# First transfers in halves, a four-tile bias product, and a new order in the prompt attention

### What is the reference?

```python
def _compress(kv, w1, pe, w2):
    ...
    for m in range(span):
        sl = slice(m * CMP_STRIDE, (m + 1) * CMP_STRIDE)
        a = jnp.einsum('bnjkgd,jkdh->bnkgh', ch, w1[sl]) + jnp.einsum('jkd,jkdh->kh', pe[sl], w1[sl])[:, None, :]
        pre = pre + a[:, m:m + n_cmp]
    comp = jnp.einsum('bnkgh,khd->bnkgd', jax.nn.gelu(pre), w2)
```

### What was edited?

The first gather and `w1` come in two halves each, and the steps of sequence 0 wait for the half they use. The loads of `x` are put behind the first two blocks of `w_ada`. The position bias, before sixteen matmuls with two output partitions, now goes to four column tiles of 32 at once, with a padded operand, and a selection matmul adds the four. All six `w_ada` blocks stand among the later steps (at n = 10, 11, 15, 16, 21, 22; before, two ahead of step 8 and four at 13, 14, 15, 16), and what follows from them moves eight steps or so later. In the prompt attention, ScalarE takes one more of the late key copies and VectorE copies one a turn later; the wait for the late copies stands ahead of the values of the first turn and no longer ahead of its scores; and the query tiles come as 3, 0, 2, 1 and 1, 2, 0, 3 in place of 3, 2, 1, 0 and 0, 1, 2, 3.

```diff
+        pe_wide = at("pe_wide", [P, 2 * JP, SLOT], R_HT + 11264)
...
-        ADA_AT = {JP + 5: 2, JP + 6: 3, JP + 7: 4, 2 * JP: 5}
-        ADA_TURN = 2 * JP + 2
+        ADA_AT = {JP + 2: 0, JP + 3: 1, JP + 7: 2, 2 * JP: 3, 2 * JP + 5: 4, 2 * JP + 6: 5}
+        ADA_TURN = 3 * JP
...
-        KT = [(0, 2), (G, 3), (2, 4), (4, 5), (1, 6), (5, 7)]
+        KT = [(0, 2, 0), (G, 3, 1), (2, 4, 0), (4, 5, 0), (1, 6, 0), (5, 7, 1)]
+        T_ORDER = ((3, 0, 2, 1), (1, 2, 0, 3))
...
-                for k in range(NT):
-                    t = k if m % (R // 2) else NT - 1 - k
+                for t in T_ORDER[m % (R // 2)]:
...
-            gather_cache(0)
+            halves = quad_i[:, 0, 0:2]
+            for half in range(2):
+                own_step.done(pool.tensor_scalar(halves[:, half:half + 1], stride_f[:, 0:1], 2.0, float(half), ALU.mult, ALU.add))
+            for half in range(2):
+                pool.indirect_dma_start(
+                    out=caches[0][:, half * ST // 2:(half + 1) * ST // 2].rearrange("p j c -> p (j c)"), out_offset=None,
+                    in_=half_rows, in_offset=bass.IndirectOffsetOnAxis(ap=halves[:, half:half + 1], axis=0),
+                ).then_inc((cache_in[0], half_in)[half], 16)
             pool.wait_ge(cache_in[0], 16)
+            pool.wait_ge(half_in, 16)
             gather_cache(1)
...
-                if b == 3:
+                if b == 4:
                     pool.wait_ge(rstd_made, 1)
...
-            for j in range(2):
-                for k in range(2):
-                    sp.dma_start(w1[j * d:(j + 1) * d, :, k, :], w1_rows[j, k]).then_inc(phi_in, 16)
+            for part in range(2):
+                for m in range(2):
+                    some = slice(m * JP + part * JP // 2, m * JP + (part + 1) * JP // 2)
+                    for j in range(2):
+                        for k in range(2):
+                            sp.dma_start(w1[j * d:(j + 1) * d, some, k, :], w1_rows[j, k][:, some]).then_inc(phi_in[part], 16)
...
                 for c in range(2 * JP):
-                    last = pe.matmul(ps[0:2, 3, 0:2 * HID], vec_t[:, pe0 + c:pe0 + 2 * JP + c + 1:2 * JP],
-                                     w1[:, c].rearrange("p k h -> p (k h)"), start=(c == 0), stop=(c == 2 * JP - 1))
+                    q = c % 4
+                    last = pe.matmul(ps[q * SLOT:(q + 1) * SLOT, 3, 0:2 * HID], pe_wide[:, c, :],
+                                     w1[:, c].rearrange("p k h -> p (k h)"), start=(c < 4), stop=(c >= 2 * JP - 4))
...
             pe.wait_ge(cs_made, 1)
-            for n in range(2):
-                ada_block(n)
...
+                if n == JP // 2:
+                    pe.wait_ge(half_in, 16)
...
+                    pe.wait_ge(phi_in[s // (JP // 2)], 16 * 8)
...
-                if n == 3:
-                    pe.wait_ge(kt_made[1], 3)
                 if 1 <= n < NU:
                     score(n)
...
+                if n == 3:
+                    pe.wait_ge(kt_made[0], 4)
+                    pe.wait_ge(kt_made[1], 2)
                 if 3 <= n < NU + 3:
                     value(n - 3)
...
-                if n == 0:
-                    copy_keys(act, act.copy, 3)
+                if n < 2:
+                    copy_keys(act, act.copy, 3 + n)
...
-                if n == 1:
-                    copy_keys(dve, dve.tensor_copy, 4)
+                if n == 2:
                     copy_keys(dve, dve.tensor_copy, 5)
```

More of the change, by code:

```diff
@@ L87, in program @@
     cmp_rows = cache_cmp_kv.rearrange("l n (s j) k g d -> (l n s) (j k g d)", j=ST)
+    half_rows = cache_cmp_kv.rearrange("l n (s j) k g d -> (l n s) (j k g d)", j=ST // 2)
     slc_rows = cache_slc_kv.rearrange("l n (s j) k g d -> (l n s) (j k g d)", j=4)
@@ L189, in program @@
         x_sq = at("x_sq", [P, D], R_HT + 11264)
-        pe_rows_sum = at("pe_rows_sum", [2, 2 * HID], R_KV + 4608)
+        pe_rows_sum = at("pe_rows_sum", [P, 2 * HID], R_KV + 4608)
+        pe_wide = at("pe_wide", [P, 2 * JP, SLOT], R_HT + 11264)
         wcols = [at(f"wcols{u}", [P, KC, 512], R_W + u * KC * 512 * 4) for u in range(2)]
@@ L356, in program @@
         assert z_solid[DB - 1] == [NZ - 1]
-        KT = [(0, 2), (G, 3), (2, 4), (4, 5), (1, 6), (5, 7)]
+        KT = [(0, 2, 0), (G, 3, 1), (2, 4, 0), (4, 5, 0), (1, 6, 0), (5, 7, 1)]
         assert G == 3 and len(KT) == 2 * G
         MH = H // 2
+        T_ORDER = ((3, 0, 2, 1), (1, 2, 0, 3))
+        assert NT == 4 and R == 4
         units = []
@@ L381, in program @@
         vec_in = sem("vec_in")
-        phi_in = sem("phi_in")
+        phi_in = [sem(f"phi_in{u}") for u in range(2)]
+        half_in = sem("half_in")
         dve_own = sem("dve_own")
@@ L647, in _ @@
                 m, k = divmod(j, NT)
-                t = k if m % (R // 2) else NT - 1 - k
+                t = T_ORDER[m % (R // 2)][k]
                 rows = nsa[:, t, m * P:(m + 1) * P]
@@ L692, in _ @@
                 vec_load(vec[r + k * 2 * JP:r + (k + 1) * 2 * JP, :].rearrange("c (j d) -> c j d", j=2), pe_rows[k])
-            sp.dma_start(x_rows[:, 0:NT, :], x_prompt[0].rearrange("(t p) c -> p t c", p=P)).then_inc(x_in, 16)
-            sp.dma_start(x_rows[0:NS, NT, :], x_sample.rearrange("b t c -> (b t) c")).then_inc(x_in, 16)
             sp.wait_ge(ident_made, 1)
@@ L711, in _ @@
                 sp.dma_start(wcols[n % 2][:, :, 0:width], src.rearrange("(c p) n -> p c n", p=P)).then_inc(wcols_in[n % 2], 16)
+                if n == 1:
+                    sp.dma_start(x_rows[:, 0:NT, :], x_prompt[0].rearrange("(t p) c -> p t c", p=P)).then_inc(x_in, 16)
+                    sp.dma_start(x_rows[0:NS, NT, :], x_sample.rearrange("b t c -> (b t) c")).then_inc(x_in, 16)
                 if n - n_ada == 2:
@@ L819, in turn_vectors @@
                 pe.wait_ge(vec_made, 1)
-                pe0 = 5 * KC
                 for c in range(2 * JP):
-                    last = pe.matmul(ps[0:2, 3, 0:2 * HID], vec_t[:, pe0 + c:pe0 + 2 * JP + c + 1:2 * JP],
-                                     w1[:, c].rearrange("p k h -> p (k h)"), start=(c == 0), stop=(c == 2 * JP - 1))
+                    q = c % 4
+                    last = pe.matmul(ps[q * SLOT:(q + 1) * SLOT, 3, 0:2 * HID], pe_wide[:, c, :],
+                                     w1[:, c].rearrange("p k h -> p (k h)"), start=(c < 4), stop=(c >= 2 * JP - 4))
                 last.then_inc(pe_sum, 1)
@@ L829, in turn_pe_bias @@
                 for k in range(2):
-                    last = pe.transpose(ps[:, 3, 2 * HID + 2 * k:2 * HID + 2 * k + 2], pe_rows_sum[:, k * HID:(k + 1) * HID],
-                                        ident[0:2, 0:2])
+                    last = pe.matmul(ps[:, 3, 2 * HID + 2 * k:2 * HID + 2 * k + 2], pe_rows_sum[:, k * HID:(k + 1) * HID],
+                                     sel_ada[:, 0:2], start=True, stop=True)
                 last.then_inc(pe_sum, 1)
@@ L837, in ada_block @@
                 if n >= 2:
-                    pe.wait_ge(comp_k_out, 2)
-                    pe.wait_ge(comp_v_out, 2)
+                    pe.wait_ge(comp_k_out, 2 if n < 4 else 3)
+                    pe.wait_ge(comp_v_out, 2 if n < 4 else 3)
                     pe.wait_ge(ada_copied, n - 1)
@@ L849, in turn_ada @@
                 pe.wait_ge(ada_copied, n_ada)
+                pe.wait_ge(comp_k_out, 3)
+                pe.wait_ge(comp_v_out, 3)
                 for c in range(part * KC, (part + 1) * KC):
@@ L911, in _ @@
             pe.wait_ge(ident_made, 1)
-            pe.wait_ge(phi_in, 16 * 4)
             for n in range(JP):
@@ L1179, in _ @@
             pe.wait_ge(job_out[1], count[1])
-            for x, bank in KT:
+            for x, bank, _ in KT:
                 s, g = divmod(x, G)
@@ L1464, in copy_keys @@
         def copy_keys(eng, copy, k):
-            x, bank = KT[k]
+            x, bank, e = KT[k]
             s, g = divmod(x, G)
@@ L1471, in copy_keys @@
             copy(kT[0:d, s, g, :], ps[0:d, bank, :])
-            copy(kT[d:P, s, g, :], ps[0:d, bank, :]).then_inc(kt_made[x % 2], 1)
+            copy(kT[d:P, s, g, :], ps[0:d, bank, :]).then_inc(kt_made[e], 1)
         def copy_prompt_pairs(eng, s):
@@ L1523, in _ @@
             copy_sums(0)
-            for n in range(2):
-                copy_ada(n)
             act.wait_ge(sumsq_made, 1)
-            act.wait_ge(x_in, 32)
             def norm_step(s):
+                if s == 0:
+                    act.wait_ge(x_in, 32)
                 if s <= NT:
@@ L1551, in _ @@
                     copy_values(b - 1)
-                if b == 1:
+                if b == 2:
                     norm_step(s)
@@ L1731, in _ @@
             dve.memset(sumsq[:], 1.0).then_inc(sumsq_made, 1)
+            dve.memset(pe_wide[:], 0.0)
             own_step.done(dve.memset(cs_wide[:], 0.0))
@@ L1771, in add_sums @@
                    .then_inc(sums_made, 1)
-            dve.wait_ge(phi_in, 16 * 4)
             for n in range(JP):
+                dve.wait_ge(phi_in[n // (JP // 2)], 16 * 8)
```

(11 more changed lines are left out.)

### Where does the old version spend its time?

The page is one execution under the profiler, slowest core; times in us unless marked ns, Lnnn a source line. Parts: engine busy times, 40 slices in busy tenths (PEclk is TensorE's granted clock), DMA queues, the critical chain, the costliest instruction groups (busy, mean ns, idle before and its releaser), DMA issues.

```text
span 804.5 us, 15333 instructions
## 1 busy us (share of the span) xinstructions
PE 735.1 (91%) x6221; PEld 534.0 (66%) x6221; DVE 417.6 (52%) x920; ACT 295.5 (37%) x794; POOL 110.5 (14%) x178
## 2 busy tenths in 40 slices
PE   0889999999998999999978899999999999998995
PEld 0857699999985778855545565666766677664441
DVE  0746568888873143203374576666444444443544
ACT  0327344444441011100155556563333333562411
POOL 2300160000000000000088202112112121000000
PEclk9999999999999999999999899999999999979998
DMA  9995934444000311220066710002176767332121
GB/s 247 335 347 213 403 139 157 157 158 157 1 1 1 97 40 53 79 86 1 1 219 284 293 58 1 2 1 93 56 239 230 243 219 248 130 137 64 53 88 44
DMA packets 37529, 108.09 MB, mean 134 GB/s; under 512 B 5715, under 2 KB 21122, under 8 KB 36307
## 3 DMA queue, kind: packets, MB, share of 16 engines
q1 hardware_dynamic: 31699, 56.77, 21.2%
q0 software_dynamic: 5760, 50.33, 16.8%
HBM read 101.80 MB, written 11.55 MB: 141 GB/s over the span
## 4 chain that ended last, share of the span: by engine, by line
PE 77%; DMA 5%; DVE 5%; POOL 4%; SPq 3%; ACT 3%; issue 2%; POOLq 0%; ACTq 0%; DVEq 0%
PE ps L902 13%; PE ps L1086 8%; PE ps L1084 8%; PE ps L1400 7%; PE ps L1230 6%; DMA wcols<-in_w_ada 5%; PE ps L879 5%; PE ps L1161 3%; PE ps L1311 3%; PE ps L1112 3%; PE ps L1136 2%; PE ps L1295 2%; PE ps L1243 2%; SPq L675 2%; PE ps L1256 2%
## 5 line engine op out<-in xcount | busy, mean ns | idle before, releaser
L902 PE MATMUL ps<-xd,w 128*128 128x192 f32 (+1 forms) x512 | 93.0, 325 | 0.0
L902 PEld LDWEIGHTS ps<-xd,w 128*128 128x128 f32 x512 | 84.8, 190 | 0.0
L879 PE MATMUL ps<-ident,cache 128*128 128x128 f32 x384 | 54.3, 279 | 20.0 <-DMA w<-in_phi_w 19.1
L1086 PE MATMUL ps<-wcols,hT 128*128 128x384 f32 (+1 forms) x192 | 66.8, 507 | 3.0 <-issue 3.0
L1230 PE MATMUL ps<-zw,hT 128*128 128x256 f32 x256 | 65.2, 396 | 3.1 <-ACT z_gate L1640 2.2
L1084 PE MATMUL ps<-hT,wcols 128*128 128x288 f32 x256 | 64.7, 410 | 0.0
L879 PEld LDWEIGHTS ps<-ident,cache 128*128 128x128 f32 x384 | 46.2, 145 | 25.8 <-issue 23.3
L1415 ACT COPY xt<-ps 64x384 f32<-64x384 f32 x64 | 30.2, 471 | 85.2 <-PE ps L879 84.9
L1950 DVE TENSOR_REDUCE peak<-ps 128x2 f32<-128x1024 f32 (+3 forms) x48 | 39.5, 823 | 36.5 <-PE ps L1115 36.5
L1603 ACT ACTIVATE probs<-ps,peak 128x512 f32<-128x512 f32 (+3 forms) x96 | 49.9, 526 | 19.6 <-DVE peak L1950 19.2
L1086 PEld LDWEIGHTS ps<-wcols,hT 128*128 128x128 f32 x192 | 36.8, 194 | 30.3 <-issue 15.1
(11 more groups left out here) (332 smaller groups left out, 1183.9 us busy)
## 6 DMA issues: line engine op xcount, KB each, us to landing
wcols<-in_w_ada SPq DMA_DIRECT2D x6, 2048.0 KB, 10.5
win_rows<-in_state_win_kv SPq DMA_DIRECT2D x8, 768.0 KB
out<-in_state_win_kv SPq DMA_DIRECT2D x1, 6048.0 KB
zw<-in_w_in SPq DMA_DIRECT2D x4, 1024.0 KB, 6.6
wcols<-in_w_in SPq DMA_DIRECT2D x2, 1536.0 KB, 12.4
w_o<-in_w_out SPq DMA_DIRECT2D x1, 3072.0 KB, 11.3
w<-in_phi_w SPq DMA_DIRECT2D x4, 512.0 KB, 8.7
x_rows<-in_x_prompt SPq DMA_DIRECT2D x1, 2048.0 KB, 16.5
```

The source lines that it names most:

```text
L879: last = pe.transpose(ps[:, (2 * n + j) % 3, c * P:(c + 1) * P], caches[b % 2][:, 2 * s + j, c * P:(c + 1) * P], ident[:])
L902: last = pe.matmul(out, w[:, k, :], x[:, k * G:(k + 1) * G, 0:width], start=(s == 0 and k == 0), stop=(s == JP - 1), skip_group_check=True)
L1086: last = pe.matmul(ps[:, job_bank[j], 0:width], hT[:, c, t * P:(t + 1) * P], w[:, c, col:col + width], **flags)
```

### What were the times without the change?

| | us |
|---|---|
| median of three runs | 807.26 |
| profiled execution | 806.2 |
| its span | 804.5 |
| PE busy | 735.1 (91%) |
| DVE busy | 417.6 (52%) |
| ACT busy | 295.5 (37%) |
| first stage, to about | 235 |
| prompt attention and the keys it turns | about 420 to 555 |

### What did the forecast say?

PE was taken to bound the kernel, waiting for data where the change acts first. From 807.3 us, 22 us off the first stage and 1 us off the attention gave about 785 us, range 779 to 792.

### Did it help?

The kernel now needs 1.2% less time.

The kernel after takes 797.1 us, the median of four runs (794.34 to 797.83), beside 807.55 us of before; the ratio is 0.988, with a 95% interval of 0.986 to 0.990. Timed again beside later runs it took 798.69 us beside 806.84 us, a ratio of 0.989 (0.986 to 0.992). The forecast was 785 us, with a range of 779 to 792.

A forecast was written before the change was run, and what follows sets the result against it.

The forecast's parts named there:

- 22 us on the first stage: First stage: forecast to end 22 us earlier, all on the path.
- An earlier first matmul, 10 us, starting near 13 or 14: Start of the first stage: half of w1 and of the rows let PE start near 13 or 14, not 23.39; 10 us.
- The bias product, 5 us: First stage: bias product of 7.07 us set beside a four-column-tile w_ada block of 1.92 us, so 5 us go.
- Step 8 near 42, set by the second gather: First stage: step 8 begins near 42, when the second gather lands, not just after 61; 19 us earlier.
- Minus 7 us for waits on w_ada: First stage: new block spacing removes most of 8.90 us of w_ada transfer in the chain at step 15; minus 7.
- The two blocks' 3.8 us: First stage, after step 8: the two w_ada blocks moved from ahead of it come back later, plus 4 us.
- The attention, minus 1 us: Prompt attention: little gain in the first group, at most 0.8 us in each later one; 1 us in all.
- a way to the other side: Whole kernel: late halves, waits for w_ada, gathers and exponentials undo the gain; about 811 us; chance of slower 0.015.
- a gain of up to 0.8 us in each later group: Later attention groups: PE busy 30.16 of 31 us, so the new tile order gives at most 0.8 us in each.
- the earlier key copies: First attention group: swallowed in PE's 5.27 us gap set by GpSimd; only a little more score work done ahead.

### Why the kernel became 1.2% faster, and not the 2.8% that was forecast

The main cause of the gain is that PE gets to step 8 of the first stage, the first step of the second sequence, at 47.8 us in place of 61.2. That takes three things together.

- The halved first transfers start PE at 15.6 us for 23.4. With them made whole again the input projection began 5.7 us later than in one profile of the kernel after and 8.1 us later than in another, and the kernel took 803.7 us beside 805.1 of before.
- The bias product in four column tiles took 1.9 to 2.5 us for 7.07. Two kernels that differ in the first stage by it alone began the projection at 242.5 and 246.9, 4.4 us apart.
- The w_ada blocks no longer stand ahead of step 8, nor the load of x ahead of w_ada. With the halves and the tiles kept but the blocks and the load of x put back, PE stood 9.3 us for w_ada, step 8 began at 62.9 and the kernel took 814.8 us beside 805.1 of before. The blocks and the load of x were put back together, so the shares of the two are not known. In a variant of the kernel after, with x behind w_ada and step 8 at 44.3 us, the second block, which stands ahead of step 11, still waited for its columns until 53.98 us; so a block ahead of step 8 would hold it up with either place of x, but how long was not measured.

This last move alone gained nothing (projection at 246.9 for 246.4, and 810.3 us beside 805.1). So the move gives nothing by itself, but without it the rest gives nothing either.

The forecast put 22 us on the first stage and 1 us on the attention, 785 us in all. The mechanism of the first stage was right in kind; the sum failed on the price of the waits on w_ada, on what sets step 8, and on the tile order. Point by point:

- **An earlier first matmul, 10 us, starting near 13 or 14.** Right in kind and too large: 15.6 us, 14.6 in a second profile of the same kernel, so 7.8 to 8.8 us. The transfer that landed last was the first half of the rows, not `w1`.
- **The bias product, 5 us.** Right in size: 4.4 us. The estimate came from a w_ada block that moved as many columns over four column tiles in 1.92 us, and where the clock stayed up the new product took 1.93. The Trainium skill, page "TensorEngine Tiling (Array Packing)", section Key Properties, says that different tiles can load weights and multiply in parallel; the trace agrees, with 32 instructions of 256 columns in 7.07 us on one tile and in 1.93 us over four.
- **Step 8 near 42, set by the second gather.** Wrong. It began at 47.8 (45.9 in the second profile), and the gather did not set it: it was issued at 22.68 us, and no gather of that kernel took more than 14.6 us to land. PE stood still for 2.1 us while VectorE ran 1.5 us of small jobs on ramp and pool_bd and then copied the turned history out of the bank that step 8 writes. These had been hidden under the two w_ada blocks. With that copy put first, step 8 began at 44.3 after a gap of 0.3 us. Of the 5.8 us, the gap is thus about 1.8, the later first matmul about 2, and the lower clock over the bias product and the small products behind it about 1.2 (2.47, 0.66 and 1.02 us for 1.93, 0.42 and 0.61 in the second profile).
- **Minus 7 us for waits on w_ada.** Wrong, the largest single error, and a misreading of a view. The chain of waits of the kernel before had a piece of 8.90 us of w_ada transfer, from 82.99 to 91.89. But that chain follows one thread back from the end. It went into the transfer because the transfer released the block last, while PE was busy with other steps for 7.36 of these 8.90 us. The timeline of PE has only 0.93 us of idle time ahead of that block, and 0.65 ahead of the one before it:

```profile
86.33 1.92 PE L843 MATMUL ps<-wcols,cs_wide 128*32 128x512 f32 x16 [0.65 <-DMA wcols<-in_w_ada]
...
91.93 1.92 PE L843 MATMUL ps<-wcols,cs_wide 128*32 128x512 f32 x16 [0.93 <-DMA wcols<-in_w_ada]
```

All PE waits on w_ada behind step 8 came to 1.6 us, so that is all there was to win. From step 8 to the projection the forecast had 185.2 + 4 - 7 = 182.2 us, and it took 189.0. The two blocks' 3.8 us came. PE's idle time there fell by 2.5 us (8.3 to 5.8), but its busy time rose by 2.5 us more than the two blocks (176.9 to 183.3), with the granted clock at 0.50 around step 8. In the kernel with the history copied first, where the clock stayed at 1.00, the busy time was 181.0 us.

- **The attention, minus 1 us.** Wrong for the tile order, which costs time. The forecast named PE's waits for exponentials as a way to the other side, and counted a gain of up to 0.8 us in each later group all the same, from the PE idle time of 31 us inside the second group; the whole group had 2.1 us of it (42.74 busy of 44.86). With the order 3, 0, 2, 1 the second group took 45.3 us for 44.9 and the third 49.2 to 49.4 for 48.0 to 48.3, in five profiles with the new order and three with the old; with only the old order put back they took 44.87 and 48.03. The chain over these two groups passed through the exponentials for 11.7% of the time and through the maxima for 9.4%, for 5.0% and 3.7% before. That a short tile beside a long one leaves PE too little to do while those of the long one are made is a reading of these shares; it was not tested by itself. GpSimd did swallow the earlier key copies, as forecast: PE's gap in the first group was 6.46 us for 5.27. But the stretch behind the third group took 16.5 us for 18.2, at a clock of 1.00 for 0.91, in every kernel with the other edits of the attention. So from the start of the projection to the first top of the samples it took 323.7 us before, 323.9 with the moved w_ada blocks alone, 322.2 with those other edits and the old order, and 323.9 with the new order too (323.9 in three profiles, 324.8 and 325.7 in two others): the other edits gave some 1.5 us, and the order took it back. Why that stretch got shorter was not found.

Added up: the forecast's terms make 23.2 us (19.2 to step 8, 3 behind it, 1 in the attention). The kernel fell 5.8 us short at step 8, 6.8 us short behind it, 1.3 us short in the attention, and it took 1.0 us more than before from the first top of the samples to the end. That is the way to the 8.4 us between the profiled spans, within 0.1 us; the medians differ by 10.45 us.

The stretch from the last sample scores to the output projection also decides what is seen of a gain. In the kernel after, profiled twice, it took 25.3 and 28.2 us from the last top on, with the granted clock at 0.50 for ten us of the slower one. What sets which of them an execution gets was not found. In the profiled executions this stretch took back 1.4 of the 2.2 us by which the kernel with the history copied first was ahead at the projection, whose median was no better (798.35 us for 798.69). And it was 4.0 of the 4.2 us by which the span of the kernel with the move of the blocks alone was longer than before, whose median was 810.3 us for 805.1. Each of these is read from one profile of a kernel.

### What carries over to other kernels?

Read a wait in the timeline of the waiting engine, or in the list of waits, before it enters a sum: a transfer in the chain that ended last shows what released an instruction, and its length is not idle time. When work is moved away from a point, list what ran under it, small jobs of another engine above all, for they come onto the path. Before two sizes of work are made to alternate, ask what the engines behind PE need for the large one. Time won ahead of a wait is only kept if the wait moves too, so price parts of such a change together and not one by one.

### What did the runs show of the hardware?

- A wait costs more than its length. With the w_ada blocks and the load of x put back, PE stood 9.33 us; the granted clock was 0.50 from 54.05 to 62.8, and two blocks of 16 instructions took 3.64 us each for 1.92. That fits the two levels of 1.2 and 2.4 GHz of which the Trainium skill tells (page "TensorE: Matmul & The Clock Gate", section What's actually happening). The lower level came without a long gap too. In the kernel after it was there from 43 us on, in the bias product, behind a wait of 1.35 us, and lasted over the gap of 2.13 us till about 53. In the second profile of that kernel the bias product ran at 1.00, and the clock was 0.50 from 48 to 50 us, behind the gap of 2.17 us. With the gap at 0.30 us it stayed at 1.00 there.
- In the late part of the samples, PE ran at 0.50 for ten us on end although the profile has it busy in all of them (10.00 of 10.00 us), in the kernel with the move of the blocks alone and in the second profile of the kernel after.
- The first transfers in halves, with 128 KB loads of w1 in place of 512 KB, took SyncE 16.4 us to issue for 5.4, and the last of the vector loads behind them was issued at about 24 us for 21. PE did not wait for it in the kernel after; with the blocks and the load of x put back it waited 2.12 us for the history rows.
